# The gate's last two weight blocks laid between the attention steps of one layer

## The diff under test

- Blocks 6 and 7 of the query/gate weights (gate tiles 4 to 7, 96 matmuls) leave the row of blocks and are issued by `late_gate` inside the steps 0 to 23, four matmuls per step, into PSUM bank 7. Their sigmoid is made of an exponential on ScalarE, then a minimum and an add and a reciprocal in four pieces on VectorE.
- Values, inverse sums and all scales but the first use bank 6, and their order is changed to suit: the inverse sums are spread a step later, the two scales lie in different steps, the values come before the turns of their step.
- The two first scales are issued in the middle of block 5 instead of behind block 6.
- Turned probabilities have two buffers, one of which is `key_w`; the load of the next key weights, which went out before the steps, is issued behind them.

```diff
--- before.py
+++ after.py
@@ -796,7 +796,7 @@
             act.wait_ge(qk_read, u + 1)
             act.dma_start(d_qk[h, :, T * m:T * m + T], qk_out[:]).then_inc(qk_stored, 16)
 
-        def fold_read_out(act, u, bank_):
+        def fold_read_out(act, u, bank_, key_free=True):
 
             h, m = u // 4, u % 4
             act.wait_ge(fold_made, u + 1)
@@ -809,7 +809,7 @@
                 load_query(act, u + 2)
             if m == 3:
                 act.wait_ge(fold_read, u + 1)
-                if h < 3:
+                if h < 3 and key_free:
                     load_key(act, h + 1)
 
         def turned_read_out(act, u, bank_):
@@ -2471,7 +2471,8 @@
         qgs = fixed("qgs", [P, 1])
         LOW = slice(32, 48)
         otile = tiles("otile", 25, shape=[P, T])
-        pr, ptr = tiles("pr", 64, 4), [tiles(f"ptr{b}", 8 + 4 * b, 4) for b in range(4)]
+        pr, ptr = tiles("pr", 64, 4), [key_w, tiles("ptr1", 70, 4)]
+        EARLY = KT // 2
         oh, ol = tiles("oh", 48, KT, F32R), tiles("ol", 32, KT, F32R)
         sums = fixed("sums", [P, 4, 2, 4])
         top = fixed("top", [P, 4])
@@ -2491,6 +2492,8 @@
             inverse, spread = signal("sum_inverse"), signal("sum_spread")
             x_squared, x_added, x_summed = signal("x_squared"), signal("square_added"), signal("square_summed")
             gated, weighted, rounded, parted = signal("o_gated"), signal("o_weighted"), signal("o_rounded"), signal("o_parted")
+            late_made, late_read = signal("late_gate_made"), signal("late_gate_read")
+            late_raised, late_done = signal("late_gate_raised"), signal("late_gate_done")
 
             def item(n):
 
@@ -2502,7 +2505,10 @@
             def turn_bank(n):
                 return 4 + n % 2
 
-            VALUES, SPREAD = 6, 7
+            VALUES, GATE = 6, 7
+
+            def scale_bank(i, j):
+                return VALUES if i or j else GATE
 
             @block.sync
             def _(sp):
@@ -2521,6 +2527,26 @@
                     made[0] += 1
                     n = made[0] - NACC
                     return [] if n <= 0 else [q_read.at(n) if n <= KT else g_read.at(n - KT)]
+
+                def late_gate(first, n):
+
+                    for at in range(first, first + n):
+                        tile_, step_ = EARLY + at // (3 * KT), at % (3 * KT)
+                        q, k, m = q0 + 4 + tile_ // 2, step_ // 3, tile_ % 2
+                        slot = q % SPL
+                        wh = whi[:, slot].rearrange("p (k c) -> p k c", k=KT)
+                        wl = wlo[:, slot].rearrange("p (k c) -> p k c", k=KT)
+                        w, x = ((wh, hh), (wh, hl), (wl, hh))[step_ % 3]
+                        if step_ == 0:
+                            turn["begun"] = max(turn["begun"], q + 1)
+                            pe.wait_ge(w_split, q + 1)
+                            if tile_ > EARLY:
+                                pe.wait_ge(*late_read.at(tile_ - EARLY))
+                        o = pe.matmul(ps[:, GATE], w[:, k, P * m:P * m + P], x[:, k], start=step_ == 0, stop=step_ == 3 * KT - 1)
+                        if step_ == 0 and m == 0:
+                            o.then_inc(w_used, 1)
+                        elif step_ == 3 * KT - 1:
+                            o.then_inc(*late_made.inc())
 
                 def length_sums(j, half):
 
@@ -2533,11 +2559,11 @@
 
                 def scale(i, j):
 
-                    if i >= 2:
-                        pe.wait_ge(*(gated if j else weighted).at(i - 1))
+                    if i >= 2 and j == 0:
+                        pe.wait_ge(*weighted.at(i - 1))
                     elif i:
-                        pe.wait_ge(*pair_normed.at(j + 1))
-                    pe.matmul(ps[:, VALUES if j else SPREAD], pair_rows[:, i], rms_split[:, j], start=True,
+                        pe.wait_ge(*pair_normed.at(2 * i + j))
+                    pe.matmul(ps[:, scale_bank(i, j)], pair_rows[:, i], rms_split[:, j], start=True,
                               stop=True).then_inc(*gain_spread.inc())
 
                 def scores(s):
@@ -2547,7 +2573,7 @@
                     if s >= 2:
                         pe.wait_ge(*raised.at(2 * s - 2))
                     else:
-                        pe.wait_ge(*g_read.at(2 * s + 6))
+                        pe.wait_ge(*g_read.at(2 * s + 2))
                     w = P * (t + 1)
                     for h in range(2):
                         rr = slice(64 * h, 64 * h + 64)
@@ -2559,7 +2585,7 @@
                                   start=False, stop=False)
                         pe.matmul(to[:, P * t:w], unit_r[:, 0], unit_r[:, 1], start=False, stop=True).then_inc(*scored.inc())
 
-                def turn(n):
+                def turn_p(n):
                     t = n // 2 % 4
                     if n == 0:
                         pe.wait_ge(fold_read, 12)
@@ -2574,49 +2600,71 @@
                     pe.wait_ge(*copied.at(8 * i + 8))
                     if i + 1 < KT:
                         pe.wait_ge(*pair_normed.at(2 * i + 4))
+                    else:
+                        pe.wait_ge(*weighted.at(i))
                     for k in range(4):
                         for h in range(2):
                             g = 2 * i + h
                             o = pe.matmul(ps[64 * h:64 * h + 64, VALUES, P * k:], vtok[:, k, 64 * g:64 * g + 64],
-                                          ptr[g % 4][:, k, P * k:], start=k == 0, stop=k == 3)
+                                          ptr[g % 2][:, k, P * k:], start=k == 0, stop=k == 3)
                     o.then_inc(*totalled.inc())
 
                 def spread_sums(i):
 
                     pe.wait_ge(*inverse.at(i + 1))
+                    pe.wait_ge(*gated.at(i + 1))
                     for t in range(4):
                         for h in range(2):
-                            o = pe.matmul(ps[64 * h:64 * h + 64, SPREAD, P * t:P * t + P],
+                            o = pe.matmul(ps[64 * h:64 * h + 64, VALUES, P * t:P * t + P],
                                           sums[:, i % 2 + 2, h, t:t + 1].broadcast_to([P, 64]), ident, start=True, stop=True)
                     o.then_inc(*spread.inc())
                 qk_product(pe, 11, 2)
                 q0 = firsts["fq"][1]
                 block_by_tile(pe, q0, hh, hl, normed, bank_free=bank_free)
                 pe.wait_ge(qk_read, 12)
-                for j in range(1, 8):
-                    block_of(pe, q0 + j, 0, hh, hl, KT, 256, bank_free=bank_free)
-                    if j <= 4:
-                        length_sums(j <= 2, (j - 1) % 2)
-                    if j == 6:
+                for j in range(1, 6):
+                    if j == 5:
+                        block_of(pe, q0 + j, 0, hh, hl, KT, 256, mn=1, bank_free=bank_free)
                         pe.wait_ge(*rows_made.at(3))
                         scale(0, 0)
                         scale(0, 1)
+                        block_of(pe, q0 + j, 0, hh, hl, KT, 256, m0=1, mn=1, tell=False, bank_free=bank_free)
+                    else:
+                        block_of(pe, q0 + j, 0, hh, hl, KT, 256, bank_free=bank_free)
+                    if j <= 4:
+                        length_sums(j <= 2, (j - 1) % 2)
                 fold_product(pe, 11, 4)
                 scores(0)
+                late = 0
+
+                def fill(n):
+                    nonlocal late
+                    n = min(n, 3 * KT * EARLY - late)
+                    late_gate(late, n)
+                    late += n
                 for s in range(NS):
                     i, t = s // 4, s % 4
+                    opening = s % 6 == 0
                     if s + 1 < NS:
                         scores(s + 1)
+                    if t == 1 and i:
+                        spread_sums(i - 1)
+                    if not opening:
+                        fill(1)
+                    if t == 0 and i:
+                        values(i - 1)
+                    turn_p(2 * s)
+                    if t == 2 and i + 1 < KT:
+                        scale(i + 1, 1)
+                    if not opening:
+                        fill(2)
+                    turn_p(2 * s + 1)
                     if t == 1 and i + 1 < KT:
                         scale(i + 1, 0)
-                        scale(i + 1, 1)
-                    turn(2 * s)
-                    turn(2 * s + 1)
-                    if t == 0 and i:
-                        values(i - 1)
-                        spread_sums(i - 1)
+                    fill(4 if opening else 1)
                 values(KT - 1)
                 spread_sums(KT - 1)
+                pe.wait_ge(*late_read.at(EARLY))
                 first_bank("acc")
 
                 def fo_block(j):
@@ -2661,9 +2709,9 @@
                     i, h, t = item(n)
                     g = 2 * i + h
                     act.wait_ge(*turned.at(n + 1))
-                    if t == 0 and i >= 2:
```

(47 more changed lines are left out.)

## The program it belongs to

```python
# layer 1, forgetting attention; T = 512 tokens, 16 heads of 64, D = 1024
q, gate = (h @ w_qg)[..., :D], (h @ w_qg)[..., D:]
q = rms_norm(split_heads(q), q_gain)          # k is normed the same way in shared_kv
s = einsum('bhqd,bhkd->bhqk', q, k) * 64**-0.5 + Fq[..., :, None] - F[..., None, :]
s = where(kpos <= qpos, s, -inf)              # causal, swept in blocks of 128 queries
p = softmax(s)                                # exp(s - max) / sum
o = einsum('bhqk,bhkd->bhqd', p, v)
y = (o * sigmoid(gate)) @ w_o
```

## The kernel as it stood

| | |
|---|---|
| time, median of 3 | 2558.77 us (2554.51 to 2559.11) |
| profiled execution, its time and its span | 2556.14 us, 2554.4 us |
| mean granted clock of TensorE | 0.987 |
| busy share: PE, DVE, ACT, POOL | 96%, 49%, 29%, 60% |
| attention steps in the trace | about 1034 to 1139 us |

### One profiled run, no edit

How to read it: one execution, slowest core, us unless ns; L and a number is a source line. 1 busy time by engine, 2 the same in 40 slices (tenths; PEclk the granted TensorE clock), 3 DMA queues, 4 the chain that set the end, 5 groups by cost and what they waited for, 6 DMA issues and landing times. The chain is left out here.

```text
span 2554.4 us, 36315 instructions
## 1 busy us (share of the span) xinstructions
PE 2457.1 (96%) x14692; PEld 1930.0 (76%) x14692; DVE 1253.9 (49%) x1853; ACT 742.8 (29%) x1440; POOL 1524.4 (60%) x772
## 2 busy tenths in 40 slices
PE   5999988999999999999999999999999999999998
PEld 4767676788888777667888877888775478787886
DVE  7737347775562254443544426876485643121212
ACT  5744433331120212543311212333324431111210
POOL 4784726677777676116988883533262067754774
PEclk9999999999999999999999999999999999999999
DMA  7322426566552232103656532333344273311221
GB/s 283 107 83 75 117 84 261 230 239 223 226 220 95 91 107 86 53 2 144 231 214 223 204 116 95 117 116 116 142 144 149 101 295 133 113 66 67 82 99 66
DMA packets 89901, 358.81 MB, mean 140 GB/s; under 512 B 27288, under 2 KB 41112, under 8 KB 52384
## 3 DMA queue, kind: packets, MB, share of 16 engines
q1 hardware_dynamic: 64992, 227.69, 24.8%
q10 hardware_dynamic: 24768, 129.12, 13.3%
HBM read 317.70 MB, written 39.06 MB: 140 GB/s over the span
## 5 line engine op out<-in xcount | busy, mean ns | idle before, releaser
L530 POOL TENSOR_TENSOR whi<-wraw,con_sb 128x512 fp32r<-128x512 f32 (+1 forms) x305 | 625.7, 2071 | 831.4 <-PE ps L586 611.3
L534 POOL TENSOR_TENSOR wlo<-wraw,whi 128x512 fp32r<-128x512 f32 (+1 forms) x305 | 796.1, 2630 | 12.8
L586 PE MATMUL ps<-hh,whi 128*128 128x512 f32 x936 | 365.7, 391 | 0.0
L586 PE MATMUL ps<-hh,wlo 128*128 128x512 f32 x936 | 364.3, 389 | 0.0
L586 PE MATMUL ps<-hl,whi 128*128 128x512 f32 x936 | 364.2, 389 | 0.0
L586 PEld LDWEIGHTS ps<-hh,whi 128*128 128x128 f32 x936 | 175.7, 188 | 41.0 <-issue 4.6
L586 PEld LDWEIGHTS ps<-hh,wlo 128*128 128x128 f32 x936 | 175.7, 188 | 36.6
L586 PEld LDWEIGHTS ps<-hl,whi 128*128 128x128 f32 x936 | 175.8, 188 | 36.0
L586 PE MATMUL ps<-midh,whi 128*128 128x512 f32 x512 | 199.7, 390 | 0.0
L586 PE MATMUL ps<-midh,wlo 128*128 128x512 f32 x512 | 199.2, 389 | 0.0
L586 PE MATMUL ps<-midl,whi 128*128 128x512 f32 x512 | 199.2, 389 | 0.0
(11 more groups left out here) (511 smaller groups left out, 4622.1 us busy)
## 6 DMA issues: line engine op xcount, KB each, us to landing
wraw<-wst SPq DMA_DIRECT2D x162, 1024.0 KB, 4.8
cond_w<-wcond ACTq DMA_DIRECT2D x68, 1024.0 KB, 4.8
first_w<-wcond SPq DMA_DIRECT2D x8, 1024.0 KB, 19.6
mod_w<-wcond SPq DMA_DIRECT2D x8, 1024.0 KB, 13.5
d_v<-key_and_query ACTq DMA_DIRECT2D x4, 1536.0 KB, 5.4
d_s<-ssb ACTq DMA_DIRECT2D x4, 1536.0 KB, 5.2
sld<-d_s SPq DMA_DIRECT2D x4, 1536.0 KB, 7.0
vld<-d_v SPq DMA_DIRECT2D x16, 384.0 KB, 3.4
```

Of the source, the lines that this page charges most:

```text
L530: o = pool.tensor_tensor(whi[:, s, c], wraw[:, f, c], C("zero").broadcast_to([P, width]), ALU.add)
L534: o = pool.tensor_tensor(wlo[:, s, c], wraw[:, f, c], whi[:, s, c].bitcast(F32), ALU.subtract)
L586: o = e.matmul(ps[:, b, :nt], w[:, k, mc], x[:, k0 + k, t0:t0 + nt], start=first and k == 0 and j == 0, stop=final and k == nk - 1 and j == 2)
```

## Forecast, written ahead of the run

The prediction took TensorE to bound the kernel. Its terms summed as +6.1 - 4.6 + 4 + 2 = +7.5 us, taken as +4.5 because switches may be hidden, giving 2563 us, range 2552 to 2574.

## On the chip

| | before | changed |
|---|---|---|
| time, median | 2554.6 us (2552.3 to 2559.11, 8 runs) | 2565.77 us (2561.96 to 2567.88, 8 runs) |
| profiled execution, time | 2556.14 us | 2564.49 us |
| profiled execution, span | 2554.4 us | 2562.7 us |
| mean granted clock | 0.987 | 0.986 |

What follows compares the result with a forecast made beforehand.

Steps and rivals of the forecast that it cites:

- The wait for the divisors: Ahead of the loop, in the middle of the sixth query/gate block: TensorE waits about 4.3 us, then about 1.8 us of clock.
- The held pass in the loop: In the loop, GpSimd's weight splits can hold a VectorE pass on SBUF operands alone: 2 us more on TensorE.
- The switching of the filler: In the loop, filler splits runs of transposes and scores: 0.1 us per added switch, two in most of 24 steps, 4 us.
- recovered waits for exponentials: In the loop, waits for exponentials total 5.6 us, partly in steps without filler, so about 2.8 us are recovered.
- The start of the loop: First exponential no longer queues behind the key load's two issues: 0.8 us gained at least, perhaps 1 us more of clock.
- four terms: Whole kernel: wait and clock ahead of the loop +6.1, gains -4.6, switches +4, held VectorE pass +2, sum +7.5 us.
- The cut from 7.5 to 4.5 us: Sum of +7.5 us taken as +4.5, since the switches may be hidden behind the filler's streams.

## Review

### Why the forecast was right in its main term and too low in its sum

The forecast was 2563 us, 2552 to 2574, with slower by over 0.2% the likeliest single outcome (0.47). The kernel took 2565.77 us, inside the range, and is slower, by 0.39%. Against its base of 2558.77 us, a median of three, the forecast said +4.2 us, and about 10 were measured. That the two times lie only 2.8 us apart is in part luck: the base was 4.2 us above the median of all eight runs before, 2554.6 us.

**The main cause.** Two passes of VectorE collide with GpSimd's low-part split of a weight block and keep TensorE waiting, and in the changed kernel's profile the clock falls behind both waits. The first makes the divisors' low part (4.90 us, where the same operation took 0.75 us without a split beside it). It was as long before; the change moved its reader, the first scale products, from behind block 6 into the middle of block 5, so TensorE idled 3.93 us. The second is the late gate's minimum-and-add (4.76 us instead of 0.42), which exists only since the change, beside a split that the change had moved into the loop. With the scales put behind block 5 the kernel's ratio to the kernel before fell from 1.0039 to 1.0019, with the late gate's VectorE work two steps later to 1.0024, with both to 1.0001 (0.9992 to 1.001): within the interval the whole loss is gone with the gate still inside the loop.

**The wait for the divisors** was forecast at 4.3 us and 1.8 us of clock. Measured: 3.93 us idle, a granted clock of 0.60 for the next 4 us, and 5.81 us in the stretch. Right, and read entirely off the timeline before: the end of the slow divisor pass against the middle of the block.

**The held pass in the loop** was forecast at 2 us. It cost 3.6 us (a gate interval of 19.73 us against 16.14 with the work two steps later). Where the same wait of 1.81 us stood without a fall of the clock behind it, in the kernel with the scales behind block 5, the interval was 18.62 us: so 2.5 us are the wait's and 1.1 the clock's (0.63 in the next 4 us), which the forecast left out. The Trainium skill (SBUF — State Buffer, "🔬 SBUF: two separate sides") says that a GpSimd operation and a VectorE operation in a 2-port performance mode, or one with two SBUF inputs against a GpSimd operation that reads SBUF, exclude each other for a whole instruction. By that rule the traces agree: the two held passes (4.90 and 4.76 us) end within 0.6 us behind GpSimd's. Norms and maxima, which read PSUM, kept their 0.75 and 1.29 us beside a split, and so did a reciprocal in SBUF, 0.95 us, under the 4.60 us split.

**The switching of the filler** (the moved gate matmuls between the loop's own) was forecast as a loss of 4 us at 0.1 us per added switch, a price that came from no row, and its gain as 2.8 us of recovered waits for exponentials. Four filler matmuls per step are 16 a pair, 16 x 0.2266 = 3.63 us; on top of the 12.33 us of a pair before this gives 15.96 us, or 15.57 without the 0.39 us that TensorE waited in each pair. The undisturbed pairs took 15.6 to 15.9, so at most 0.3 us a pair is left for switching, where the forecast's price makes 0.8. No run shows a cost of the switches; a smaller one is not excluded.

**The missing term** is the new order on one PSUM bank, which the forecast did not price. With the gate whole ahead of the loop and the rest of the change kept (order, shared bank, two buffers, key load behind the loop), the loop was 110.72 us; with the key load moved alone on the kernel before, 102.82 us (both runs with the clock up at the start and down at the end). So the order and what goes with it cost 110.72 - 102.82 = 7.9 us. 1.0 us of it lies in each of six pairs, where the key scale comes 2.45 us behind the query's and TensorE waits 0.8 us for its norm, which stands behind VectorE's maxima, and 0.2 us for the bank. These waits replace one of 0.39 us for an exponential; the other 0.4 us is time in which TensorE counts as busy (12.34 us of a pair instead of 11.94). 2 us lie about the end, 1.1 of them (1.86 against 0.75 us from the last gate multiplication to the output projection) because the inverse sums wait until the values have been read from the bank that both now use. The filler in turn hid most of this: with it, and the two collisions removed, the loop was 126.36 us, 15.64 us more for 21.75 us of matmuls, so 6.1 us were recovered. The interleaving works, but mainly on waits which the same change had made.

**The start of the loop** was forecast at 0.8 us, with perhaps 1 us of clock. The key load issued behind the loop, alone on the kernel before, took 3.44 us out of it, as TensorE's first wait fell from 1.56 to 0.85 us and the clock stayed up. But in that profile the clock fell at two other places that had kept it before, in the last pair for 1.70 us and 50 us behind the attention for 2.78 us, and the ratio was 1.0002 (0.9993 to 1.0011). In the changed kernel's profile, too, the first wait is 0.85 us and the clock stays at 1.00 there, and there is a fall behind the attention for 1.6 us. So the 3.44 us cannot be booked as a gain.

Put together, for the profiles: loop after = 104.56 + 21.75 - 3.44 (start) + 7.9 (order) - 6.1 (filler) + 3.6 (collision) = 128.3 us, and 128.23 were measured. The order's 7.9 and the filler's 6.1 us come from loops that all had the slow last pair, and the loops before and after had none, so it drops out of this sum. These terms are differences of the same few loops, so that they meet the measured loop shows only that the clock's 1.70 us in the last pair and the collision add up; it is no proof of each term. Ahead of the loop +5.8 us.

The forecast's four terms added up to 7.5 us, and the two stretches together grew by 7.7. That too is luck: the gains came out larger than forecast (3.4 and 6.1 us against 1.8 and 2.8) and the 4 us for switching did not appear, and the order's 7.9 us, which nobody had priced, made up for both. The cut from 7.5 to 4.5 us, on the ground that the switches may be hidden, is what made the forecast too low. What stays open is the -0.99 us up to the length sums in the one profile, and why TensorE is busy 0.4 us longer in each pair of the new order.

### What to carry to other kernels

Before work is moved between the steps of a loop, ask what each engine's idle time in the loop amounts to (here 0.39 us of each 12 on TensorE): a filler cannot recover more than that, and a rearrangement that makes room for it, as a shared bank does, adds waits of its own. Test such a rearrangement without the filler, too. A reader that is moved forward must be set against the end of its producer as the timeline shows it, the producer's slowest instance included. New VectorE passes on SBUF operands alone must be laid clear of GpSimd's passes, as the minimum-and-add shows. And a clock that stays up in one stretch of one profile is not yet a gain: look for falls at other places, and at the time of many runs.

### What the runs showed of the hardware

- A minimum-and-add on 128x512 in SBUF took 0.42 us alone and 4.76 us beside a GpSimd split; one more operation with SBUF operands alone went from 0.75 to 4.90 us. A reciprocal of 128x128 in SBUF took 0.94 to 0.95 us in either case.
- A fall of TensorE's clock did not follow from a wait alone. Behind a wait of 1.8 us in the loop the granted clock of the next 4 us was 0.63 in one profile and 1.00 in another. With the first wait of the loop cut from 1.56 to 0.85 us the clock did not fall there (1.00 instead of 0.50), and fell 95 us later, in a last pair whose own waits had not changed and where it had been 1.00, and once more 50 us behind the attention (0.50 instead of 1.00). These falls cost 1.7 and 2.8 us.
- Single 128x512 matmuls laid between short transposes and scores cost at most about 0.3 us a pair: pairs with 16 of them took 15.6 to 15.9 us, where the two works apart need 15.96, or 15.57 without the pair's wait of 0.39.
